# Expert slots of the first two experts computed first in a mixture-of-experts router, weight splits moved around it

**Profile.** How to read it: one execution, slowest core, us unless ns; L and a number is a source line. 1 busy time by engine, 2 the same in 40 slices (tenths; PEclk the granted TensorE clock), 3 DMA queues, 4 the chain that set the end, 5 groups by cost and what they waited for, 6 DMA issues and landing times.

```text
span 2321.5 us, 34065 instructions
## 1 busy us (share of the span) xinstructions
PE 2047.8 (88%) x13945; PEld 1622.1 (70%) x13945; DVE 1252.2 (54%) x1777; ACT 1034.3 (45%) x1392; POOL 376.5 (16%) x371
## 2 busy tenths in 40 slices
PE   4899979999998999879999749999998997899995
PEld 3687434457886887577777628786788996777774
DVE  2375102255445334368888653925554655688884
ACT  2332422333125333437777533254324444677772
POOL 3056000002420000011111110910132000111110
PEclk9898979869999999979999959999999997899997
DMA  8535667500001342249999935562000672899994
GB/s 245 132 107 146 192 206 222 188 1 2 2 2 55 91 109 73 73 152 378 389 387 393 334 101 103 100 121 67 2 3 2 145 182 91 291 376 362 392 392 158
DMA packets 248305, 392.82 MB, mean 169 GB/s; under 512 B 8046, under 2 KB 131204, under 8 KB 248048
## 3 DMA queue, kind: packets, MB, share of 16 engines
q1 hardware_dynamic: 232512, 339.76, 46.7%
q0 software_dynamic: 14640, 47.99, 5.9%
q10 hardware_dynamic: 1024, 3.22, 0.4%
HBM read 369.84 MB, written 21.10 MB: 168 GB/s over the span
## 4 chain that ended last, share of the span: by engine, by line
PE 67%; DMA 14%; DVE 8%; ACT 5%; issue 4%; POOL 1%; ACTq 0%; DVEq 0%; SPq 0%; POOLq 0%
PE bank L827 34%; DMA W<-in_moe_w_gate_dram 8%; PE bank L811 3%; DVE W_R L2236 2%; PE bank L1323 2%; PE bank L1060 2%; PE bank L1039 2%; PE bank L1325 2%; PE bank L1324 2%; PE bank L1139 2%; DMA W<-in_w_in_dram 2%; DMA T<-h_rows,slot_tok 2%; PE bank L1144 2%; PE bank L852 2%; PE bank L879 1%
## 5 line engine op out<-in xcount | busy, mean ns | idle before, releaser
L827 PE MATMUL bank<-T_R 128*128 128x512 f32 (+1 forms) x1792 | 525.0, 361 | 59.4 <-DVE T_R L1865 34.7
L2236 DVE TENSOR_TENSOR W_R<-W,T_R 128x2048 fp32r<-128x2048 f32 x192 | 430.7, 2285 | 16.3 <-ACT T_R L1750 14.7
L1750 ACT ACTIVATE T_R<-W 128x2048 fp32r<-128x2048 f32 x192 | 367.4, 1918 | 137.9 <-DMA W<-in_moe_w_gate_dram 61.9
L827 PEld LDWEIGHTS bank<-T_R 128*128 128x128 f32 x1792 | 335.8, 197 | 111.4 <-issue 46.1
L827 PE MATMUL bank<-T_R,W_R 128*128 128x512 f32 (+1 forms) x1088 | 387.3, 356 | 0.0
L827 PEld LDWEIGHTS bank<-T_R,W_R 128*128 128x128 f32 x1088 | 213.2, 196 | 26.5
L1323 PE MATMUL bank<-T_R 128*128 128x512 f32 x512 | 206.5, 403 | 18.3 <-DVE W_R L2236 18.3
L811 PE MATMUL bank<-C,T 128*128 128x128 f32 (+2 forms) x731 | 123.7, 310 | 107.8 <-DVE T L2367 34.8
L811 PEld LDWEIGHTS bank<-C,T 128*128 128x128 f32 (+2 forms) x731 | 94.7, 158 | 162.9 <-DVE T L2367 35.7
L1325 PE MATMUL bank<-T_R 128*128 128x512 f32 x512 | 200.9, 392 | 0.0
L1324 PE MATMUL bank<-W_R,T_R 128*128 128x512 f32 x512 | 200.5, 392 | 0.0
(11 more groups left out here) (262 smaller groups left out, 3215.3 us busy)
## 6 DMA issues: line engine op xcount, KB each, us to landing
W<-in_w_in_dram SPq DMA_DIRECT2D x64, 1024.0 KB, 11.2
W<-in_moe_w_gate_dram SPq DMA_DIRECT2D x64, 1024.0 KB, 8.8
W<-in_moe_w_up_dram SPq DMA_DIRECT2D x64, 1024.0 KB, 8.4
W<-in_moe_w_down_dram SPq DMA_DIRECT2D x64, 1024.0 KB, 7.7
W<-in_w_ada_dram SPq DMA_DIRECT2D x48, 1024.0 KB, 9.2
y_rows<-T POOLq DMA_DIRECT2D x32, 512.0 KB, 6.5
W<-in_w_out_dram SPq DMA_DIRECT2D x8, 1024.0 KB, 6.7
W<-in_w_branch_na_dram SPq DMA_DIRECT2D x4, 1024.0 KB, 5.3
```

Of the source, the lines that this page charges most:

```text
L827: last = mm(bank[b][:, TOK - w_:TOK], a_, r_, start=(k == 0), stop=(k == n - 1))
L1750: sc.activation(flat(hi_exp(C_, q)), flat(w_view(C_, 4)), ACT.Copy).then_inc(s_hi, 1)
L2236: ve.tensor_tensor(flat(lo_view(C_, 4)), flat(w_view(C_, 4)), flat(hi_exp(C_, q)), ALU.subtract).then_inc(s_lo, 1)
```

**Timings so far.**

- time, median of 3 runs: 2320.72 us (2317.17 to 2329.86)
- profiled execution: its own time / its span: 2323.18 us / 2321.5 us
- TensorE matmul, busy: 2047.8 us (88% of the span)
- VectorE / ScalarE / GpSimd, busy: 1252.2 us (54%) / 1034.3 us (45%) / 376.5 us (16%)
- mean granted TensorE clock: 0.922
- HBM traffic: 392.82 MB in DMA packets, 168 GB/s over the span

**Reference program.**

```python
def grouped_moe(h, w_router, router_bias, w_gate, w_up, w_down):   # D_MODEL 1024, 16 experts in 4 groups, D_EXPERT 512
    tok = h.reshape(b * t, d)
    scores = jax.nn.sigmoid((tok @ w_router).astype(jnp.float32))
    biased = scores + router_bias.astype(jnp.float32)
    group_score = lax.top_k(biased.reshape(-1, N_GROUPS, EXPERTS_PER_GROUP), 2)[0].sum(-1)
    group = jnp.argmax(group_score, axis=-1)
    in_group = (jnp.arange(N_EXPERTS) // EXPERTS_PER_GROUP)[None, :] == group[:, None]
    _, top_idx = lax.top_k(jnp.where(in_group, biased, -jnp.inf), TOP_K)          # TOP_K 2
    top_w = jnp.take_along_axis(scores, top_idx, axis=-1)
    top_w = top_w / jnp.sum(top_w, axis=-1, keepdims=True)
    combine = jnp.sum(jax.nn.one_hot(top_idx, N_EXPERTS) * top_w[..., None], axis=1)
    hidden = jax.nn.silu(jnp.einsum('nd,edf->nef', tok, w_gate)) * jnp.einsum('nd,edf->nef', tok, w_up)
    hidden = hidden * combine[..., None]
    return jnp.einsum('nef,efd->nd', hidden, w_down).reshape(b, t, d)
```

**Patch.** The high and low parts of expert 0's chunks 0 and 1 are made during the last tiles of the output projection. The sigmoid comes directly behind the logits on ScalarE; chunks 2 and 3 are split after the copies of the transposed rows. TensorE makes four of the row transposes ahead of the scores' transposes. The one-hot matrices have three buffers. The slots of experts 0 and 1 are copied out after three one-hot matrices and their gathers start then; matrices 3 to 6 follow before the row transposes, 7 to 15 in threes between expert 0's four chunk products. On VectorE the last of them, the copy of the other slots, expert 0's `hidden` and the computation of the way back (`tok_slot`) now stand ahead of the low parts of chunks 4 and 5.

```diff
--- before.py
+++ after.py
-T_HROW, T_GATHER = 24, 24
+T_HROW, T_GATHER = 0, 24
...
-        onehot = nc.alloc_sbuf_tensor_at("onehot", [P, 2, TOK], F32R, offset=t_at + 4 * TOK * T_ONEHOT)
+        onehot = nc.alloc_sbuf_tensor_at("onehot", [P, 3, TOK], F32R, offset=t_at + 4 * TOK * T_ONEHOT)
...
-            e["rd"] = on("router_dve", ["comb", "rk", "ov", "flag", "slots", "back"])
+            e["rd"] = on("router_dve", ["comb", "rk", "ov", "slots01", "slots", "flag", "back"])
...
-            b_ = T_HI_EXP + 4 * ((C_ - q_ + 2) % N_HI_EXP)
+            b_ = T_HI_EXP + 4 * ((C_ - q_ + 3) % N_HI_EXP)
...
                 pool.wait_ge(e["hrd"], 16 * (NTT - e["t0"] // P))
-                pool.wait_ge(e["rd"].sem, e["rd"]["slots"])
+                pool.wait_ge(e["rd"].sem, e["rd"]["slots01"])
 
                 def gather_x(x_):
                     pool.indirect_dma_start(T[:, T_XROW + 2 * (x_ % 2):T_XROW + 2 * (x_ % 2) + 2, :].rearrange("p a b -> p (a b)"), None,
                                             h_rows[l], bass.IndirectOffsetOnAxis(ap=slot_tok[:, x_:x_ + 1], axis=0)).then_inc(e["xg"][x_ % 2], 16)
                 gather_x(0)
                 gather_x(1)
+                pool.wait_ge(e["rd"].sem, e["rd"]["slots"])
                 for x_ in range(N_EXPERTS):
                     if x_ + 2 < N_EXPERTS:
...
 
+                def h_turned(n_):
+
+                    tt, hf = divmod(n_, 2)
+                    if n_ >= t0 // 64 + 4:
+                        pe.wait_ge(e["hrc"].sem, e["hrc"][n_ - 4] - t0 // 64)
+                    for i in range(4):
+                        last = tp(bank[(6, 7, 2, 3)[n_ % 4]][:, P * i:P * i + P], H[:, 4 * hf + i, P * tt:P * tt + P])
+                    last.then_inc(e["hr"].sem, 1)
+
+                for n_ in range(t0 // 64, t0 // 64 + 4):
+                    h_turned(n_)
                 pe.wait_ge(e["ra"].sem, e["ra"]["sig"])
                 for tt in range(t0 // P, NTT):
                     last = tp(bank[4][:, 16 * tt:16 * tt + 16], T[0:16, T_ONEHOT, P * tt:P * tt + P])
                 last.then_inc(e["rp"].next("scores"), 1)
-
-                for n_ in range(t0 // 64, 2 * NTT):
-                    tt, hf = divmod(n_, 2)
-                    if n_ >= t0 // 64 + 2:
-                        pe.wait_ge(e["hrc"].sem, e["hrc"][n_ - 2] - t0 // 64)
-                    for i in range(4):
-                        last = tp(bank[6 + n_ % 2][:, P * i:P * i + P], H[:, 4 * hf + i, P * tt:P * tt + P])
-                    last.then_inc(e["hr"].sem, 1)
+                for n_ in range(t0 // 64 + 4, 2 * NTT):
+                    h_turned(n_)
                 pe.wait_ge(e["rd"].sem, e["rd"]["comb"])
                 for tt in range(t0 // P, NTT):
                     for t_ in range(t0 // P, tt + 1):
...
-                for x_ in range(N_EXPERTS):
+                def slots_of(x_):
+
                     pe.wait_ge(e["oh"].sem, e["oh"][x_])
                     for tt in range(t0 // P, NTT):
-                        last = mm(bank[4][:, 4 * x_:4 * x_ + 4], onehot[:, x_ % 2, P * tt:P * tt + P], pair[:, tt, x_, :],
+                        last = mm(bank[6 if x_ < 2 else 4][:, 4 * x_:4 * x_ + 4], onehot[:, x_ % 3, P * tt:P * tt + P], pair[:, tt, x_, :],
                                   start=(tt == t0 // P), stop=(tt == NTT - 1))
                     last.then_inc(e["ohp"].next(x_), 1)
-                pe.wait_ge(e["rd"].sem, e["rd"]["ov"])
+
+                pe.wait_ge(e["hrc"].sem, 2 * NTT - t0 // 64)
+                for x_ in range(3):
+                    slots_of(x_)
                 mm(bank[5][:, 256:257], cm("ones"), mx[:, 0, 0:1], start=True, stop=True).then_inc(e["rp"].next("flag"), 1)
+                for x_ in range(3, 7):
+                    slots_of(x_)
 
                 def rows_turned(x_, x0):
 
                     i = x0 % 2
...
+                def half_tile(x_, i, c0, up, c_):
+
+                    xt, xt_lo = (T_R[:, t_ + 2 * i:t_ + 2 * i + 2, :].rearrange("p a (k s) -> p (a k) s", k=4) for t_ in (T_XT, T_XT_LO))
+                    C_ = q + c0 + 2 * up + c_
+                    pe.wait_ge(s_lo, x_ * 6 + (K + c0 + 2 * up + c_ + 1))
+                    w_hi, w_lo = hi_exp(C_, q), lo_view(C_, 4)
+                    for k in range(4):
+                        mm(bank[up][:, :], xt[:, 4 * c_ + k, :], w_hi[:, k, :], start=(c_ + k == 0), stop=False)
+                        mm(bank[up][:, :], xt[:, 4 * c_ + k, :], w_lo[:, k, :], start=False, stop=False)
+                        last = mm(bank[up][:, :], xt_lo[:, 4 * c_ + k, :], w_hi[:, k, :], start=False, stop=(c_ + k == 4))
+                    last.then_inc(e["used"], 1)
...
 
                 rows_turned(0, 0)
                 rows_turned(0, 1)
+                for c_ in range(4):
+                    half_tile(0, 0, 0, c_ // 2, c_ % 2)
+                    for x_ in range(7 + 3 * c_, 10 + 3 * c_) if c_ < 3 else ():
+                        slots_of(x_)
                 pe.wait_ge(e["rd"].sem, e["rd"]["flag"])
-                pe.wait_ge(e["xcd"], e["n16"] + 1)
-                first_tiles(0, 0, 0, 0)
-                first_tiles(0, 0, 0, 1)
                 body(0, 0)
...
+                def chunk_hi(x_, c_):
+
+                    C_ = q_x + c_
+                    act.wait_ge(s_chunk[C_ % RING], x_ * 16 + 16 * (C_ // RING + 1))
+                    sc.activation(flat(hi_exp(C_, q_x)), flat(w_view(C_, 4)), ACT.Copy).then_inc(s_hi, 1)
+
+                q_x = q + MERGE_CHUNKS
...
+                        if v - SPLIT_MERGE in (5, 6):
+                            chunk_hi(0, v - SPLIT_MERGE - 5)
...
-                for c_ in range(4):
-                    chunk_hi(0, c_)
                 act.wait_ge(e["rp"].sem, e["rp"]["logits"])
                 sc.activation(T[0:16, T_ONEHOT, lat], bank[4][0:16, lat], ACT.Sigmoid).then_inc(e["ra"].next("sig"), 1)
                 for n_ in range(t0 // 64, 2 * NTT):
                     act.wait_ge(e["hr"].sem, n_ + 1 - t0 // 64)
-                    sc.activation(T[:, T_HROW + n_, :], bank[6 + n_ % 2][:, :], ACT.Copy).then_inc(e["hrc"].sem, 1)
+                    sc.activation(T[:, T_HROW + n_, :], bank[(6, 7, 2, 3)[n_ % 4]][:, :], ACT.Copy).then_inc(e["hrc"].sem, 1)
+                for c_ in (2, 3):
+                    chunk_hi(0, c_)
                 def rows_hi(x_, x0):
...
                         last.then_inc(s_taken[u % 2], 1)
+                        if m in (5, 6):
+                            chunk_lo(0, m - 5)
...
-
-                for c_ in range(4):
-                    chunk_lo(0, c_)
                 dve.wait_ge(e["rp"].sem, e["rp"]["scores"])
...
-                for x_ in range(N_EXPERTS):
-                    if x_ >= 2:
-                        dve.wait_ge(e["ohp"].sem, e["ohp"][x_ - 2])
...
+                def one_hot(x_):
+
+                    if x_ >= 3:
+                        dve.wait_ge(e["ohp"].sem, e["ohp"][x_ - 3])
+                    oh_ = onehot[:, x_ % 3, :].rearrange("p (t s) -> p t s", t=NTT)[:, tr]
                     ve.tensor_tensor(oh_, cm("iota").unsqueeze(1).broadcast_to([P, nt, P]), R_(3)[:, :, x_:x_ + 1].broadcast_to([P, nt, P]),
                                      ALU.is_equal).then_inc(e["oh"].next(x_), 1)
+
+                def slots_in(xs, name):
+
+                    slots = bank[4 if xs.start else 6][:, 0:64].rearrange("p (n w) -> p n w", w=4)
+                    dve.wait_ge(e["ohp"].sem, e["ohp"][xs.stop - 1])
+                    ve.tensor_copy(slot_tok[:, xs], slots[:, xs, 0])
+                    lk(ve.tensor_copy(slot_comb[:, xs], slots[:, xs, 1]))
+                    ve.tensor_tensor(slot_comb[:, xs], slots[:, xs, 2], slot_comb[:, xs], ALU.add).then_inc(e["rd"].next(name), 1)
+
+                def rows_lo(x_, x0):
+
+                    i = x0 % 2
+                    for hf in range(2):
+                        dve.wait_ge(e["xca"], x_ * 2 + (e["n32"] + 2 * x0 + hf + 1))
+                        last = ve.tensor_tensor(T_R[:, T_XT_LO + 2 * i + hf, :], bank[2 + hf][:, :], T_R[:, T_XT + 2 * i + hf, :], ALU.subtract)
+                    last.then_inc(e["xcd"], 1)
+
+                for x_ in range(3):
+                    one_hot(x_)
+                slots_in(slice(0, 2), "slots01")
+                for x_ in range(3, 7):
+                    one_hot(x_)
+                chunk_lo(0, 2)
+                rows_lo(0, 0)
+                for x_ in range(7, 10):
+                    one_hot(x_)
+                chunk_lo(0, 3)
+                rows_lo(0, 1)
+                for x_ in range(10, N_EXPERTS):
+                    one_hot(x_)
+                slots_in(slice(2, N_EXPERTS), "slots")
                 dve.wait_ge(e["rp"].sem, e["rp"]["flag"])
                 ve.tensor_scalar(flag[:], bank[5][:, 256:257], 1.0, None, ALU.min).then_inc(e["rd"].next("flag"), 1)
-                dve.wait_ge(e["ohp"].sem, N_EXPERTS)
-                slots = bank[4][:, 0:64].rearrange("p (n w) -> p n w", w=4)
```

(41 more changed lines are left out.)

**Outcome.** Run time went down by 0.62%.

Over six runs each, before and after the change:

| | before | after |
|---|---|---|
| time, median (lowest to highest) | 2318.94 us (2317.0 to 2329.86) | 2306.19 us (2300.35 to 2310.56) |
| ratio to before, 95% interval | | 0.9938 (0.9914 to 0.9962) |
| profiled execution: its own time / its span | 2323.18 / 2321.5 us | 2303.86 / 2302.1 us |
| mean granted TensorE clock | 0.922 | 0.926 |
| TensorE matmul / VectorE / ScalarE, busy | 2047.8 / 1252.2 / 1034.3 us | 2040.4 / 1250.5 / 1033.5 us |

What follows compares the result with a forecast made beforehand. The weight DMA, full at 391 GB/s, bounds the expert loop, which can only start earlier. Net 9 to 10 us in layer 0 and 7.5 us in layer 1 give 17 us, 16 kept after clock losses: 2305 us, range 2296 to 2316 us.

Steps and rivals of the forecast that it cites:

- the 16 us: Whole kernel: 17 us won over both layers, of which 16 us are kept after clock losses.
- The loop can only start earlier, and what it starts earlier lasts to the end.: Expert loops: paced by the DMA at 391 GB/s, engines full, so both layers' shifts, 17 us, last to the end.
- The first one-hot 6.5 us earlier in layer 0, the ranking 6.7 us earlier in layer 1.: Router: layer 0 without 7.2 us of splits, less four transpose groups, 6.5 us; layer 1 without VectorE's 8.9 us, 6.7 us.
- The slots of experts 0 and 1 after three one-hot products: Ahead of the gather: three products awaited instead of 16; layer 0 slots 13 us earlier again, layer 1 15 us in all.
- The terms given for the 13 us: Layer 0 slots: sixteen one-hot products take 14.2 us, 0.89 each; experts 0 and 1 wait for three instead.
- the 1 us set aside for the stores of the rows: Gather in layer 0: the stores of the rows may hold it 1 us.
- One-hot products between the chunk products give back 4 us in layer 0 and 2.7 us in layer 1.: Expert 0's chunk products: one-hot products between them cost 4 us in layer 0 (nine, partly at higher clock), 2.7 in layer 1.
- A wait of 4.7 us: Ahead of chunk 4, each layer: VectorE's hidden product (0.75 us), way back (1.6) and low part (2.25) cause a 4.7 us stall.
- 1 us for clock losses in all.: Both layers: clock losses lower the 17 us won to the 16 us kept.
- The strongest way to a slower kernel, the low clock through the first two experts.: First two experts: interrupted TensorE stays at 0.43 us per matmul, not 0.23; 10 us per layer, with fuller stalls 2325 us.

Runs made afterwards that it cites:

- the wait away: Full change with the low parts of chunks 4 and 5 ahead of expert 0's hidden product on VectorE; 2286.57 us, ratio 0.9876 to the kernel before.

**Why the prediction was right.**

The main cause of the outcome: the expert loop of each layer runs at a fixed pace (an expert every 18.65 us or so, weights streaming at 391 GB/s in layer 0 before and after), and the change starts it earlier, 8.6 us in layer 0 and 7.0 us in layer 1, most of it (13.6 of 15.6 us) because expert 0's weight splits no longer stand ahead of the router's sigmoid and ranking. With the splits moved alone (and four groups of row transposes drawn ahead, as in the change) the kernel took 0.9956 of the time before (10.2 us less, 5.8 to 14.8 by the interval), with the early slots alone 0.9991 (not distinguishable from no change), with all of it 0.9938 (14.4 us less, 8.8 to 19.9).

The prediction was 2305 us, that is 2320.72 us less 16 us; the median came out at 2306.19 us. That the two lie 1.2 us apart is luck: the timed runs of the change spread over 10 us, and the kernel before had a median of 2318.94 us over six runs and 2315.75 us over nineteen later ones. What the prediction can be held to is the 16 us, against 15.6 us by the stages and 14.4 us by the times. Step by step:

- *The loop can only start earlier, and what it starts earlier lasts to the end.* Shown. The rest of layer 0's loop took 267.16 us before and 266.65 us after, and 266.2 to 270.0 us over all five kernels. The sharpest test is the full change with two low parts moved on VectorE besides, ahead of the hidden product: its stages up to the settled loop are 28.9 us shorter than before, and its time is 28.7 us shorter by the ratio 0.9876 (22.0 to 35.7 us by the interval). That it is the DMA that paces the loop was read from the trace and not tested apart: its engines are full there (share 1.04), but TensorE too is busy for 231.44 of 240 us.
- *The first one-hot 6.5 us earlier in layer 0, the ranking 6.7 us earlier in layer 1.* Right for the ranking, short for the one-hot in layer 0. Counted from the norm, VectorE's ranking begins after 23.5 us instead of 29.9 us in layer 0, and after 14.8 us instead of 21.7 us in layer 1. The first one-hot matrix in layer 0 comes after 30.5 us instead of 38.5 us, 7.9 us earlier: within the ranking VectorE waited 0.73 us instead of 2.27 us for TensorE, which had row transposes in its queue there.
- *The slots of experts 0 and 1 after three one-hot products: another 13 us in layer 0, 15 us in all in layer 1, and the first chunk product some 19 us earlier in layer 0.* Right in size. In layer 0 the gather starts 20.8 us earlier counted from the norm, 12.8 us of them between the first one-hot and the gather. The terms given for the 13 us don't make it up, though: 13 products of 0.89 us are 11.6 us. The copy waits for the second expert's product and not for the third, and two cost 1.85 us. From the norm to the first chunk product it takes 45.2 us instead of 65.2 us in layer 0, and 32.7 us instead of 47.8 us in layer 1. The gather itself took 4.95 us instead of 4.22 us in layer 0, within the 1 us set aside for the stores of the rows; that the stores did it isn't shown.
- *One-hot products between the chunk products give back 4 us in layer 0 and 2.7 us in layer 1.* Right in layer 0, too large in layer 1: from the first chunk product to the hidden product the chain is 4.0 us and 1.4 us longer. Three experts' one-hot products take 1.23 us in layer 0, at the full clock, where the row of 16 took 0.89 us for each expert, and 0.56 us in layer 1, where there are half as many.
- *A wait of 4.7 us, because the hidden product and the way back stand ahead of chunk 4's low part.* Right: TensorE waited 4.92 us in layer 0 and 4.72 us in layer 1.
- *1 us for clock losses in all.* Too small by 3 us, the term that was mis-sized most. After the wait TensorE runs at the 1.2 GHz level (granted clock 0.51 in the 4.7 us behind it), ten matmuls at 0.43 us instead of 0.23 us, and the 24 matmuls of chunks 4 and 5 take 7.9 us in layer 0 and 7.3 us in layer 1 where 24 at 0.23 us take 5.5 us: 4.2 us for both layers. With the wait away, 7.5 and 5.7 us went per layer, wait and clock together (in layer 1 0.5 us of what is missing stands ahead of the first chunk product, where the kernels with and without the wait have the same code). The total of 16 us held all the same, in part by luck: layer 0's first chunk product came 20.0 us earlier with the longer gather included, where 19 us less 1 us had been reckoned, and layer 1's one-hot products gave back 1.3 us less, which together make up for the clock.
- *The strongest way to a slower kernel, the low clock through the first two experts.* It didn't come: among the interleaved products, from 1010 to 1022.5 us, the granted clock was 1.00. One-hot products in between, though small, left no idle time (12.41 of 12.50 us busy). The low clock came behind the 4.92 us wait, and in the kernel without that wait it did not come there.

The Trainium skill ("TensorE: Matmul & The Clock Gate", Part 1) says that the activity gate passes half or all of the clock's pulses and no ratio between the two. The durations of this trace agree: in a row of 128x512 matmuls each takes 0.43 us or 0.23 us from start to start, but for the one in which the level changes.

What the sum did not bring out is how unequal the parts are. In layer 0 the early slots bring the gather 13 us forward and give back 4.0 us among the chunk products, 4.9 us in the wait and 2.4 us of clock; in layer 1 they bring 8 us and give back 1.4, 4.7 and 1.8 us. With the wait away they are worth some 15 us of stage time (28.9 less 13.6 us), with it 2 us (15.6 less 13.6 us).

What stays open: why the rest of layer 1's loop took 272.86 us in the profiled execution of the kernel before and 266.25 to 267.66 us in the other four. Several experts there took 19.3 to 21.4 us instead of 18.65 us. It is in no part that the change touches, and was not followed up. Open too is why the stage ahead of layer 0's second norm took from 950.15 to 961.35 us in the five: it varies by nearly as much as the change is worth, with the moved splits in it or not.

**What to carry to other kernels.**

When a serial stage feeds a loop that is paced by a stream, the stage's length is paid one to one, so look first at what stands in the queues of its engines without belonging to it: here taking out 7 to 9 us of splits that nobody needed yet gave 13.6 us of stage time over both layers, the whole reordering of the slots, as the change has it, 2 us. When work is then squeezed between the first steps of the loop, follow the in-order queue of each engine past the last step that was moved: of the 13 us that the early slots gain in layer 0, 7.3 us went because the hidden product and the way back (2.4 us together) had slipped ahead of the next chunk's low part (2.2 us), and the engine had idle stretches of 2 to 3 us for it just before. Judge by stages counted from a common mark, not by the difference of two spans.

**What the runs showed of the hardware.**

- A TensorE idle time of 4.92 us cost 7.3 us in layer 0: 4.9 us of waiting and 2.4 us at the lower clock behind it, in a stretch in which the engine was busy all the time. With the wait taken away the stage was 7.5 us shorter; in layer 1, where the wait was 4.72 us, 5.7 us. In the steady loop, where TensorE is idle for 8.6 of 240 us in all, the granted clock stayed at 1.00.
- The same one-hot product (128x4 out, 128x128 weights) took 0.22 us each in a row of 64, in a stretch with a granted clock of 0.63, and 0.10 us each (1.23 us for twelve) between full-size matmuls.
- The activation table load ahead of the sigmoid takes 1.28 us and starts before ScalarE's wait for the logits, so with the sigmoid moved forward it is hidden behind the logits' matmuls. In the kernel before, it stood in the chain of waits behind the splits, from 987.11 us. The timeline of ScalarE after the change:

```profile
980.64 1.28 ACT L1771 ACT_TABLE_LOAD   x1
982.57 0.59 ACT L1771 ACTIVATE T<-bank 16x512 f32<-16x512 f32 x1 [0.65 <-PE bank L1272]
```
